# The front of a head pair: T of batch 0 ahead of the own exponents, two weight low parts in its waits

## The chip, the cores and the metric

The kernel runs on all 8 cores of one Trainium2 chip. Each core works by itself on one of four token blocks and one half of the output columns; nothing is exchanged. The metric is the device time of the slowest core in microseconds. TensorE (PE in the rows) multiplies, VectorE (DVE) and ScalarE (ACT) work on elements, GpSimd (POOL) masks, SyncE (SP) issues the loads of weights.

## What is computed

The reference is one encoder block: a gated delta rule over 8 heads in two directions, windowed attention, a gated merge and a squared-ReLU MLP. The part around the change is the delta rule's chunk work:

```python
g = jnp.cumsum(chunks(g[..., None])[..., 0], axis=-1)
decay = jnp.exp(jnp.where(incl, g[..., :, None] - g[..., None, :], -jnp.inf))
a_kk = jnp.where(strict, jnp.einsum('bhncd,bhnsd->bhncs', k_beta, k) * decay, 0.0)
t_inv = lax.linalg.triangular_solve(eye + a_kk, jnp.broadcast_to(eye, a_kk.shape),
                                    left_side=True, lower=True, unit_diagonal=True)
a_qk = jnp.einsum('bhncd,bhnsd->bhncs', q, k) * decay
```

The output o is then normalized by its root mean square, scaled by silu(z) (this is y_tok) and goes to the projections. The projection to the branch gates, h @ w_in, is independent of all this.

## The kernel before

Before the stage of interest the kernel makes adaLN sums, the normalized input and its projections, the convolution and the attention. After it come merge, output projection and MLP. All large products run in two parts: ScalarE rounds a weight piece of 128x1024 to its high part `w_hi` (L525), VectorE subtracts to get the low part `w_lo` (L933, `split_lo_piece`), and TensorE does three matmuls per piece and k (L1354 to L1356). Four buffers of each part go round, and a raw tile of two pieces is free for the next load when its second low part is made (`lo_done`; SyncE's queue waits for it at L414, in the order of one plan).

The stage of interest works through the 8 heads in four pairs (`for p in range(PAIRS)`). A pair has ten units: batch 0 is the own block, two heads by two directions (4 units), batches 1 and 2 are one head each with the three other blocks. For each unit a 128x128 triangular matrix is inverted: first T = 1 - A at the smallest block size, then six levels that double it.

The front of a pair, by engine:
- TensorE makes the decay sums of each batch in banks 2, 4 and 5 (`decay_sums`, L1557) and the grams. Later it turns (transposes) T of each batch (`turn_t`, L1614) and begins the levels (L1630, L1636).
- VectorE makes exponents: `exponents_of(p, b)` writes `amat` (L1153). For batch 0 it also writes the own exponents `a_t` (L1157), which are not part of T and are used only behind the levels (L1201). After ScalarE's exponential, `first_inverse(p, b)` makes T (L1165, L1168, L1170).
- ScalarE takes the exponentials of `amat` (L746), of `q_d` and `a_t` (L749, L750), and copies turned matrices X out of PSUM (L757).
- GpSimd masks each batch for each level (L505), behind T of that batch.

At the border to the next pair VectorE makes the output residual, `normalize(p + 1)`, waits for `o_rstd` (the root of the output norm, L812), makes y_tok (L1248), then batch 0's exponents of the next pair, low parts, and y_lo (L1254), which needs ScalarE's y_hi (L820). TensorE's `decay_sums` of batch 2 waits for y_lo, since both use bank 5.

Into all this gate rows are woven: TensorE takes 32 rows of the gate projection per pair (`gate_rows`), two rows per piece. How far the high and low parts have come at each named point of a pair is set by two tables, `HIGHS_AT` and `LOWS_AT`, counted in pieces from the pair's start; `lows_to(p, point)` makes low parts up to the table's number. A pair has 16 pieces, so 19 at "own" is piece 3 of the next pair. The order on each engine is that of the code; engines meet only through counting semaphores. One, `exponents`, is raised four times per pair, and `decays` too; the numbers that ScalarE, VectorE and TensorE wait for follow from the order in which they are raised.

## Time and profile before

| | us |
|---|---|
| median of three runs | 1268.02 |
| lowest, highest | 1265.75, 1271.26 |
| the profiled execution | 1270.48 |
| its span, slowest core (core 2) | 1268.6 |
| its span, fastest core (core 0) | 1254.5 |
| TensorE busy | 1101.6 |
| VectorE busy | 969.6 |
| ScalarE busy | 711.2 |

The four head pairs take the stretch from 523 to 856 us on core 2. A share of busy time says little here: in the stage of interest engines wait for each other in turn, so the timeline of each engine around one border is read, with the idle time that stands ahead of an instruction and what ended it. A timeline row with xN holds N instructions in one; since VectorE begins an instruction a little before the last one is out, the distance from start to start is taken as the cost of a group.

### The profile page before, as it was taken

What the parts mean: (1) busy time and instruction counts of PE and PEld (TensorE: products, weight loads), DVE (VectorE), ACT (ScalarE), POOL (GpSimd) and SP (SyncE); (2) the same over time, 40 slices, a digit from 0 to 9 for tenths busy, and PEclk for the clock granted to TensorE, in tenths of its full rate; (3) what the DMA queues carried; (4) which work ended last, traced back from release to release, by engine and by line L of the source; (5) the groups of instructions that cost most, each with busy time, mean ns of one, the idle gap of its engine ahead of it and who ended that gap; (6) DMA issues with size and microseconds to landing.
All of it is one profiled execution on the core that took longest, in us unless ns stands there. A gap on an engine that the chain in (4) does not pass through costs nothing.

```text
span 1268.6 us, 16432 instructions; the slowest of 8 cores (1254.5 to 1268.6 us)
## 1 busy us (share of the span) xinstructions
PE 1101.6 (87%) x6486; PEld 952.4 (75%) x6486; DVE 969.6 (76%) x1151; ACT 711.2 (56%) x1035; POOL 168.2 (13%) x191
## 2 busy tenths in 40 slices
PE   0330899999999999898898998989997999999998
PEld 0230678999999997797787987968775777777776
DVE  2579675889868865686787677868978889888886
ACT  0220754454444447656556566557757777777675
POOL 0000000023211112350431512500000000000000
PEclk9965799799989998899999999999998999999999
DMA  9999587599768858546355362579997899999995
GB/s 271 319 313 324 192 273 247 194 277 299 256 214 281 273 193 251 188 155 226 122 208 196 134 232 100 179 253 297 342 340 272 287 335 345 327 340 341 327 340 198
DMA packets 48316, 325.43 MB, mean 257 GB/s; under 512 B 5648, under 2 KB 6672, under 8 KB 10864
## 3 DMA queue, kind: packets, MB, share of 16 engines
q1 hardware_dynamic: 43248, 307.11, 72.4%
q0 software_dynamic: 4992, 17.27, 4.5%
q8 instruction: 51, 0.84, 0.3%
q14 instruction: 25, 0.20, 0.1%
HBM read 319.12 MB, written 5.24 MB: 256 GB/s over the span
## 4 chain that ended last, share of the span: by engine, by line
PE 57%; DMA 18%; DVE 16%; ACT 7%; issue 3%; SPq 0%; DVEq 0%; ACTq 0%; POOLq 0%
PE bank L1354 14%; PE bank L1356 14%; PE bank L1355 13%; DMA raw<-in_wstream_dram 7%; DMA raw<-in_adastream_dram 7%; DVE w_lo L933 6%; PE bank L1630 3%; PE bank L1636 3%; ACT w_hi L525 3%; DMA raw<-in_mostream_dram 3%; DVE ada_acc L911 3%; PE bank L1385 2%; PE bank L1614 2%; ACT scaled L552 1%; DMA raw_acc<-in_wstream_dram 1%
## 5 line engine op out<-in xcount | busy, mean ns | idle before, releaser
L933 DVE TENSOR_TENSOR w_lo<-raw,w_hi 128x1024 fp32r<-128x1024 f32 x276 | 330.9, 1231 | 88.5 <-ACT w_hi L525 85.8
L525 ACT ACTIVATE w_hi<-raw 128x1024 fp32r<-128x1024 f32 x276 | 283.6, 1056 | 131.6 <-DMA raw<-in_wstream_dram 91.0
L1354 PE MATMUL bank<-w_hi,h_hi 128*128 128x512 f32 x416 | 182.3, 438 | 14.7 <-DVE w_lo L933 10.9
L1354 PE MATMUL bank<-act_hi,w_hi 128*128 128x264 f32 (+1 forms) x640 | 189.0, 295 | 2.2 <-DVE w_lo L933 2.2
L1356 PE MATMUL bank<-act_lo,w_hi 128*128 128x264 f32 (+1 forms) x640 | 185.6, 290 | 0.0
L1355 PE MATMUL bank<-act_hi,w_lo 128*128 128x264 f32 (+1 forms) x640 | 185.3, 289 | 0.0
L911 DVE SCALAR_TENSOR_TENSOR ada_acc<-raw,csilu,ada_acc 128x2048 f32<-128x2048 f32 x63 | 148.0, 2349 | 34.5 <-DMA raw<-in_adastream_dram 33.1
L1355 PE MATMUL bank<-w_hi,h_lo 128*128 128x512 f32 x416 | 169.2, 407 | 0.0
L1356 PE MATMUL bank<-w_lo,h_hi 128*128 128x512 f32 x416 | 169.1, 407 | 0.0
L1354 PEld LDWEIGHTS bank<-act_hi,w_hi 128*128 128x128 f32 x640 | 126.2, 197 | 3.6 <-issue 2.8
L1355 PEld LDWEIGHTS bank<-act_hi,w_lo 128*128 128x128 f32 x640 | 126.4, 197 | 1.1 <-issue 0.3
L1356 PEld LDWEIGHTS bank<-act_lo,w_hi 128*128 128x128 f32 x640 | 125.8, 197 | 0.0
L505 POOL TENSOR_TENSOR a_lvl<-amat,joins 128x384 f32<-128x384 f32 (+1 forms) x72 | 101.5, 1431 | 132.4 <-DVE Tm L1170 84.1
L1354 PEld LDWEIGHTS bank<-w_hi,h_hi 128*128 128x128 f32 x416 | 81.6, 196 | 40.5 <-DVE w_lo L933 17.4
L1356 PEld LDWEIGHTS bank<-w_lo,h_hi 128*128 128x128 f32 x416 | 81.2, 195 | 19.9
L1355 PEld LDWEIGHTS bank<-w_hi,h_lo 128*128 128x128 f32 x416 | 81.9, 197 | 14.0 <-issue 0.2
L933 DVE TENSOR_TENSOR w_lo<-raw_acc,w_hi 128x1024 fp32r<-128x1024 f32 x66 | 78.3, 1221 | 9.4 <-ACT w_hi L525 8.6
L933 DVE TENSOR_TENSOR w_lo<-raw_late,w_hi 128x1024 fp32r<-128x1024 f32 x66 | 78.5, 1221 | 8.1 <-ACT w_hi L525 7.2
L525 ACT ACTIVATE w_hi<-raw_late 128x1024 fp32r<-128x1024 f32 x66 | 68.1, 1056 | 19.4 <-PE bank L1356 14.0
L1385 PE MATMUL bank<-ones,ada_acc 128*128 128x1 f32 x176 | 30.1, 300 | 54.5 <-DVE ada_acc L911 54.5
L525 ACT ACTIVATE w_hi<-raw_acc 128x1024 fp32r<-128x1024 f32 x66 | 67.8, 1054 | 15.3 <-PE bank L1356 8.2
L1385 PEld LDWEIGHTS bank<-ones,ada_acc 128*128 128x128 f32 x176 | 29.7, 262 | 55.3 <-DVE ada_acc L911 55.0
(296 smaller groups left out, 1987.1 us busy)
## 6 DMA issues: line engine op xcount, KB each, us to landing
raw<-in_wstream_dram SPq DMA_DIRECT2D x123, 1024.0 KB, 9.8
raw<-in_adastream_dram SPq DMA_DIRECT2D x80, 1024.0 KB, 8.9
raw_acc<-in_wstream_dram SPq DMA_DIRECT2D x25, 1024.0 KB, 16.2
raw_late<-in_wstream_dram SPq DMA_DIRECT2D x24, 1024.0 KB, 16.8
raw<-in_mostream_dram SPq DMA_DIRECT2D x15, 1024.0 KB, 14.8
raw_late<-in_mostream_dram SPq DMA_DIRECT2D x9, 1024.0 KB, 18.3
raw<-in_adalast_dram SPq DMA_DIRECT2D x8, 1024.0 KB, 5.9
raw_acc<-in_mostream_dram SPq DMA_DIRECT2D x8, 1024.0 KB, 16.2
```

Source lines behind the costliest of these rows:

```text
L505: pool.tensor_tensor(a_lvl[b][:, :, :], amat[b][:, :, :], joins[:, lvl, :].unsqueeze(1).to_broadcast([P, batch_n[b], P]), ALU.mult).then_i ...
L525: act.activation(w_hi[q % 4][:, :], raw[buffer(pos)][:, half * PIECE:(half + 1) * PIECE], ACT.Copy).then_inc(hi_done, 1)
L552: act.activation(scaled[k % 4][:, :], xs[:, k, :], ACT.Identity, bias=mod[:, SH1 + k:SH1 + k + 1], scale=gain[:, 0, k:k + 1]).then_inc(sca ...
L911: dve.scalar_tensor_tensor(out=acc[:, :], in0=src[:, :], scalar=csilu[:, m:m + 1], in1=acc[:, :], op0=ALU.mult, op1=ALU.add).then_inc(ada_ ...
L933: dve.tensor_tensor(w_lo[q % 4][:, :], raw[buffer(POS_W[w])][:, half * PIECE:(half + 1) * PIECE], w_hi[q % 4][:, :].bitcast(FP32), ALU.sub ...
L1354: pe.matmul(out, a_hi, b_hi, start=first, stop=False)
L1355: pe.matmul(out, a_lo, b_hi, start=False, stop=False)
L1356: return pe.matmul(out, a_hi, b_lo, start=False, stop=last)
L1385: last = pe.matmul(at, part(acc, j), ones[:, 0:1], start=True, stop=section < 5)
L1614: last = pe.transpose(part(bank[X_BANK[b]], i), Tm[b][:, i, :], ident[:, :])
L1630: last = pe.matmul(part(bank[Y_BANK[b]], i), a_lvl[b][:, i, :], Xm[b][:, i, :], start=True, stop=True)
L1636: last = pe.matmul(part(bank[Y_BANK[b]], i), Ym[b][:, i, :], Tm[b][:, i, :], start=True, stop=True)
```

## The change

The own exponents become a function of their own, called behind `first_inverse(p, 0)`. So `exponents` counts batch 0, batch 1, own, batch 2 in this order, where it counted batch 0, own, batch 1, batch 2; ScalarE's order and all numbers that are waited for follow. `LOWS_AT` gets a point "norm" with 18, called between `normalize(p + 1)` and the wait for `o_rstd`; "own" (19) is called ahead of the next pair's batch 0 exponents and no longer behind them. No instruction is added or taken away.

```diff
--- before.py
+++ after.py
@@ -80,7 +80,7 @@
 assert sum(n for _, n in ROWS_AT) + ROWS_FRONT == ROWS_PAIR
 
 HIGHS_AT = {"first": 5, "front": 5, **{f"lvl{lvl}": 5 + lvl for lvl in range(1, LEVELS)}, "s0v": 13, "s1r": 15, "s2r": 17, "ends": 18, "oks": 19, "own": 20}
-LOWS_AT = {"first": 3, "front": 4, **{f"lvl{lvl}": 4 + lvl for lvl in range(1, LEVELS)}, "s0v": 12, "s1r": 13, "s1v": 14, "s2r": 15, "s2v": 16, "ends": 17, "own": 19}
+LOWS_AT = {"first": 3, "front": 4, **{f"lvl{lvl}": 4 + lvl for lvl in range(1, LEVELS)}, "s0v": 12, "s1r": 13, "s1v": 14, "s2r": 15, "s2v": 16, "ends": 17, "norm": 18, "own": 19}
 
 ADA_PAIR = 5
 ADA_PAIRS = N_ADA - ADA_PAIR * HEADS // 2
@@ -742,10 +742,10 @@
         for p in range(PAIRS):
 
             for b in range(3):
-                act.wait_ge(exponents, 4 * p + (1, 3, 4)[b])
+                act.wait_ge(exponents, 4 * p + (1, 2, 4)[b])
                 act.activation(amat[b][:, :, :], amat[b][:, :, :], ACT.Exp, scale=-1.0).then_inc(decays, 1)
-                if b == 0:
-                    act.wait_ge(exponents, 4 * p + 2)
+                if b == 1:
+                    act.wait_ge(exponents, 4 * p + 3)
                     act.activation(q_d[:, :, :], bank[2][:, :].rearrange("p (c n) -> p c n", n=P), ACT.Exp)
                     act.activation(a_t[:, :, :], a_t[:, :, :], ACT.Exp).then_inc(decays, 1)
             if p == 0:
@@ -1152,14 +1152,16 @@
             for i, (j, u) in enumerate(batch_units(b)):
                 last = dve.scalar_tensor_tensor(out=amat[b][:, i, :], in0=part(bank[(2, 4, 5)[b]], i), scalar=gc_u[:, u, 2 * p + j:2 * p + j + 1], in1=keep[:, u, :], op0=ALU.subtract, op1=ALU.add)
             last.then_inc(exponents, 1)
-            if b == 0:
-                for i, (j, u) in enumerate(batch_units(0)):
-                    last = dve.scalar_tensor_tensor(out=a_t[:, i, :], in0=part(bank[2], i), scalar=gc_u[:, u, 2 * p + j:2 * p + j + 1], in1=dk[:, u, :], op0=ALU.subtract, op1=ALU.add)
-                last.then_inc(exponents, 1)
+
+        def own_exponents(p):
+
+            for i, (j, u) in enumerate(batch_units(0)):
+                last = dve.scalar_tensor_tensor(out=a_t[:, i, :], in0=part(bank[2], i), scalar=gc_u[:, u, 2 * p + j:2 * p + j + 1], in1=dk[:, u, :], op0=ALU.subtract, op1=ALU.add)
+            last.then_inc(exponents, 1)
 
         def first_inverse(p, b):
 
-            dve.wait_ge(decays, 4 * p + (1, 3, 4)[b])
+            dve.wait_ge(decays, 4 * p + (1, 2, 4)[b])
             dve.wait_ge(grams, 3 * p + 3)
             for i, (j, u) in enumerate(batch_units(b)):
                 last = dve.scalar_tensor_tensor(out=amat[b][:, i, :], in0=part(bank[(3, 0)[j]], place_of(u)), scalar=b_u[:, u, 2 * p + j:2 * p + j + 1], in1=amat[b][:, i, :], op0=ALU.mult, op1=ALU.mult)
@@ -1175,6 +1177,7 @@
         for p in range(PAIRS):
             exponents_of(p, 1)
             first_inverse(p, 0)
+            own_exponents(p)
             exponents_of(p, 2)
             lows_to(p, "first")
             first_inverse(p, 1)
@@ -1195,7 +1198,7 @@
                 if (p, lvl) == (2, 4):
                     ada_finish(4)
 
-            dve.wait_ge(decays, 4 * p + 2)
+            dve.wait_ge(decays, 4 * p + 3)
             for j in range(2):
                 at = slice(2 * j, 2 * j + 2)
                 dve.tensor_tensor(a_t[:, at, :], a_t[:, at, :], part(bank[7], 2 + j).unsqueeze(1).to_broadcast([P, 2, P]), ALU.mult)
@@ -1240,6 +1243,7 @@
             last.then_inc(ores_done, 1)
             if p < PAIRS - 1:
                 normalize(p + 1)
+            lows_to(p, "norm")
             if p == 0:
                 dve.wait_ge(onwz, 1)
             dve.wait_ge(o_rstd, p + 1)
@@ -1247,9 +1251,9 @@
                 h = 2 * p + j
                 last = dve.scalar_tensor_tensor(out=y_tok[:, j, :], in0=bank[4 + j][:, 0:P], scalar=o_ss[:, j:j + 1], in1=z_tok[:, h * P:(h + 1) * P], op0=ALU.mult, op1=ALU.mult)
             last.then_inc(o_tok, 1)
+            lows_to(p, "own")
             if p < PAIRS - 1:
                 exponents_of(p + 1, 0)
-            lows_to(p, "own")
             dve.wait_ge(o_hi, p + 1)
             dve.tensor_tensor(y_lo[:, 2 * p:2 * p + 2, :], bank[5][:, 0:2 * P].rearrange("p (c n) -> p c n", n=P), y_hi[:, 2 * p:2 * p + 2, :].bitcast(FP32), ALU.subtract).then_inc(o_lo, 1)
         lows_to(PAIRS, "front")
@@ -1615,13 +1619,13 @@
                 last.then_inc(x_turned, 1)
 
 
-            pe.wait_ge(exponents, 4 * p + 3)
+            pe.wait_ge(exponents, 4 * p + 2)
             turn_t(0, 0)
             gate_rows(2)
             pe.wait_ge(exponents, 4 * p + 4)
             turn_t(0, 1)
 
-            pe.wait_ge(decays, 4 * p + 2)
+            pe.wait_ge(decays, 4 * p + 3)
 
             def level_y(lvl, b):
                 pe.wait_ge(a_masked, at_level(p, lvl, b))
```

The first place is VectorE at the border between pair 0 and pair 1. `vdec` is y_tok's memory, `amat_142` and `amat_143` are the exponents of batches 0 and 1, `w_lo_58` and `w_lo_59` two weight low parts.

```order
 L1110 TENSOR_TENSOR qn<-q_in,nsq_q 128x256
-L1248 SCALAR_TENSOR_TENSOR vdec<-bank,o_ss,z_tok 128x128 x2
+L933 TENSOR_TENSOR w_lo_58<-raw_50,w_hi_54 128x1024
+L1252 SCALAR_TENSOR_TENSOR vdec<-bank,o_ss,z_tok 128x128 x2
+L933 TENSOR_TENSOR w_lo_59<-raw_51,w_hi_55 128x1024
 L1153 SCALAR_TENSOR_TENSOR amat_142<-bank,u_gc,keep 128x128 x4
-L1157 SCALAR_TENSOR_TENSOR a_t<-bank,u_gc,dk 128x128 x4
-L933 TENSOR_TENSOR w_lo_58<-raw_50,w_hi_54 128x1024
-L933 TENSOR_TENSOR w_lo_59<-raw_51,w_hi_55 128x1024
-L1254 TENSOR_TENSOR y_lo<-bank,y_hi 128x256
+L1258 TENSOR_TENSOR y_lo<-bank,y_hi 128x256
 L1153 SCALAR_TENSOR_TENSOR amat_143<-bank,u_gc,keep 128x128 x3
```

The two low parts now stand ahead of y_tok and behind it, and the own exponents (`a_t`) are gone from the row.

The second place is VectorE in the front of a pair (pair 0 here; the others are alike). `Tm_151` is T of batch 0, `amat_144` holds the exponents of batch 2.

```order
 L1153 SCALAR_TENSOR_TENSOR amat_142<-bank,u_gc,keep 128x128 x4
-L1157 SCALAR_TENSOR_TENSOR a_t<-bank,u_gc,dk 128x128 x4
 L1153 SCALAR_TENSOR_TENSOR amat_143<-bank,u_gc,keep 128x128 x3
-L1165 SCALAR_TENSOR_TENSOR amat_142<-bank,u_b,amat_142 128x128 x4
-L1168 TENSOR_TENSOR Tm_151<-amat_142,joins 128x512
-L1170 TENSOR_TENSOR Tm_151<-ident,Tm_151 128x512
+L1167 SCALAR_TENSOR_TENSOR amat_142<-bank,u_b,amat_142 128x128 x4
+L1170 TENSOR_TENSOR Tm_151<-amat_142,joins 128x512
+L1172 TENSOR_TENSOR Tm_151<-ident,Tm_151 128x512
+L1159 SCALAR_TENSOR_TENSOR a_t<-bank,u_gc,dk 128x128 x4
 L1153 SCALAR_TENSOR_TENSOR amat_144<-bank,u_gc,keep 128x128 x3
```

The own exponents moved behind T of batch 0; the three T instructions only carry new line numbers.

The third place is ScalarE in the front of pair 1. `q_d` and `a_t` are the own unit's decays, `Xm_154` is X of batch 0.

```order
 L820 ACTIVATE y_hi<-bank 128x256
 L746 ACTIVATE amat_142<-amat_142 128x512
+L746 ACTIVATE amat_143<-amat_143 128x384
 L749 ACTIVATE q_d<-bank 128x512
 L750 ACTIVATE a_t<-a_t 128x512
-L746 ACTIVATE amat_143<-amat_143 128x384
 L746 ACTIVATE amat_144<-amat_144 128x384
 L757 ACTIVATE Xm_154<-bank 128x512
```

The exponential of batch 1 moved ahead of the two of the own unit.

## Rows read from the trace of the kernel before

**Rows 1.** The page's first line: span of the slowest core, range of all.

```profile
span 1268.6 us, 16432 instructions; the slowest of 8 cores (1254.5 to 1268.6 us)
```

**Rows 2.** Timeline of VectorE (start, duration, instruction, [idle before]), border of pair 1; last row pair 2.

```profile
599.01 0.42 DVE L1110 TENSOR_TENSOR qn<-q_in,nsq_q 128x256 f32<-128x256 f32 x1
602.28 0.61 DVE L1248 SCALAR_TENSOR_TENSOR vdec<-bank,o_ss,z_tok 128x128 f32<-128x128 f32 x2 [2.84 <-ACT o_ss L812]
605.23 1.13 DVE L1153 SCALAR_TENSOR_TENSOR amat<-bank,u_gc,keep 128x128 f32<-128x128 f32 x4 [2.35 <-PE bank L1557]
606.27 1.12 DVE L1157 SCALAR_TENSOR_TENSOR a_t<-bank,u_gc,dk 128x128 f32<-128x128 f32 x4
607.31 2.35 DVE L933 TENSOR_TENSOR w_lo<-raw,w_hi 128x1024 fp32r<-128x1024 f32 x2
609.58 0.42 DVE L1254 TENSOR_TENSOR y_lo<-bank,y_hi 128x256 fp32r<-128x256 f32 x1
...
612.56 0.69 DVE L1170 TENSOR_TENSOR Tm<-ident,Tm 128x512 f32<-128x512 f32 x1
...
617.52 0.56 DVE L1170 TENSOR_TENSOR Tm<-ident,Tm 128x384 f32<-128x384 f32 x1
...
686.43 1.13 DVE L1153 SCALAR_TENSOR_TENSOR amat<-bank,u_gc,keep 128x128 f32<-128x128 f32 x4 [2.40 <-PE bank L1557]
```

**Rows 3.** Chain that ended last, in order of time (start, us, what), front of pair 1.

```profile
617.99 1.23 DVE w_lo L933
...
619.27 0.50 PE bank L1354
```

**Rows 4.** Timeline of ScalarE, border and front of pair 1.

```profile
595.03 1.04 ACT L525 ACTIVATE w_hi<-raw 128x1024 fp32r<-128x1024 f32 x1
597.68 1.06 ACT L525 ACTIVATE w_hi<-raw 128x1024 fp32r<-128x1024 f32 x1 [1.61 <-PE bank L1356]
...
606.34 0.38 ACT L820 ACTIVATE y_hi<-bank 128x256 fp32r<-128x256 f32 x1 [0.69 <-PE bank L1739]
...
607.92 0.62 ACT L750 ACTIVATE a_t<-a_t 128x512 f32<-128x512 f32 x1
...
614.06 0.53 ACT L746 ACTIVATE amat<-amat 128x384 f32<-128x384 f32 x1 [2.74 <-DVE amat L1153]
614.49 0.59 ACT L757 ACTIVATE Xm<-bank 128x512 f32<-128x512 f32 x1
```

**Rows 5.** Timeline of TensorE, front of pair 1.

```profile
606.73 0.47 PE L1354 MATMUL bank<-w_hi,h_hi 128*128 128x512 f32 x1
...
610.08 0.90 PE L1557 MATMUL bank<-le,u_g 128*128 128x128 f32 x6
613.40 0.63 PE L1614 MATMUL bank<-ident,Tm 128*128 128x128 f32 x4 [2.42 <-DVE Tm L1170]
...
616.13 0.52 PE L1614 MATMUL bank<-ident,Tm 128*128 128x128 f32 x3 [0.72 <-DVE Tm L1170]
```

**Rows 6.** Timeline of all engines, front of pair 0.

```profile
528.68 1.09 PE L1614 MATMUL bank<-ident,Tm 128*128 128x128 f32 x4 [4.36 <-DVE Tm L1170]
...
529.42 0.78 PE L1354 MATMUL bank<-w_hi,h_hi 128*128 128x512 f32 x1
...
530.72 0.56 DVE L1170 TENSOR_TENSOR Tm<-ident,Tm 128x384 f32<-128x384 f32 x1
...
532.13 0.84 PE L1614 MATMUL bank<-ident,Tm 128*128 128x128 f32 x3
```

**Rows 7.** TensorE by stretch: us, busy (count), granted clock, DMA share, GB/s.

```profile
528.60:531.00 2.40, 2.32 (x8) 0.50 0.00 0
694.50:696.00 1.50, 1.40 (x6) 0.50 0.00 0
```

**Rows 8.** Timeline of VectorE, y_lo of pair 3: core 0, then core 2.

```profile
841.01 0.42 DVE L1254 TENSOR_TENSOR y_lo<-bank,y_hi 128x256 fp32r<-128x256 f32 x1
...
854.00 0.42 DVE L1254 TENSOR_TENSOR y_lo<-bank,y_hi 128x256 fp32r<-128x256 f32 x1
```

**Rows 9.** Timeline of ScalarE, last level of pair 0 on core 2.

```profile
574.13 1.06 ACT L525 ACTIVATE w_hi<-raw 128x1024 fp32r<-128x1024 f32 x1 [2.77 <-DMA raw<-in_wstream_dram]
```

## The prediction

> **What bounds the kernel now.** I read the page's first lines, then the chain of work that ended last, then the timeline of each engine across one border between head pairs. The slowest core spans 1268.6 us, the fastest 1254.5 us [rows 1]. The change touches the stage from 523 to 856 us only, in which four head pairs pass. So the question is who carries the chain at the front of a pair.
>
> In the front of pair 1 it is VectorE, without a gap [rows 2, 3]. It waits 2.84 us for the root of the output norm, makes y_tok, waits 2.35 us for TensorE's decay sums, and from 605.23 on it works through: exponents of batch 0, the four own exponents (606.27 to 607.31), two weight low parts (607.31 to 609.58), y_lo, exponents of batch 1, T of batch 0 (done 612.56 + 0.69 = 613.25), exponents of batch 2, T of batch 1, T of batch 2 (done 617.52 + 0.56 = 618.08), one more low part. Only then can the gate row, for which the chain holds TensorE at 619.27, and the first level go on [rows 3]. TensorE and ScalarE wait meanwhile: TensorE 2.42 us for T of batch 0 and 0.72 us for T of batch 1 [rows 5], ScalarE 2.74 us for the exponents of batch 2 [rows 4]. Pairs 2 and 3 show the same order and the same two waits within 0.1 us of these, so one stands for three.
>
> Pair 0 has no low part in its front. There TensorE waits 4.36 us for T of batch 0, and at the half clock its two gate rows last until 532.13, past T of batch 1, which is ready at 530.72 + 0.56 = 531.28 [rows 6]. So there TensorE decides, by 0.85 us.
>
> **The low parts.** Two subtractions per pair leave the stretch behind the own exponents: 609.58 - 607.31 = 2.27 us [rows 2]. Nothing is added, they only move. The first goes behind qn, which ends at 599.01 + 0.42 = 599.43, into the 2.84 us wait. It takes half of 2.27, so 1.15 us. Its high part was made at 595.03 + 1.04 = 596.07, which leaves 3.4 us in hand [rows 4]. The second goes behind y_tok (602.28 + 0.61 = 602.89) into the 2.35 us wait and ends near 604.1, before 605.23; its high part is done at 598.74 [rows 2, 4]. Both waits keep over 1.1 us of rest, so both parts cost nothing. Without that cover each would cost up to 1.15 us. Piece order and the four buffers stay as they were. SyncE's queue only gains: the tile that the first of them completes is free some 8 us sooner, and its next load goes out sooner. In pair 3 the same two are merge weights, ahead of a stretch where TensorE sums adaLN columns; I give them zero.
>
> **y_lo becomes bound by ScalarE.** With the low parts and the own exponents gone from in front of it, y_lo would stand at 606.27, but its high half is made at 606.34 + 0.38 = 606.72 [rows 4]. With 0.1 us for the hand-over (y_tok starts about that long after the root) it starts at 606.8 instead of 609.58. That is 2.76 us sooner; the wait gives back 0.55 of the 3.31 us that leave.
>
> **T of batch 0.** It moves with y_lo: 613.25 becomes 610.5. What it needs is there: ScalarE's first exponential and the grams. TensorE's four gate rows and the decay sums of batch 2, now at 610.08, lose a short wait for a low part and the wait for y_lo, and end near 610.5, as T of batch 0 arrives [rows 5].
>
> **The own exponents.** The same four instructions, 1.04 us [rows 2], now stand behind T of batch 0 and in front of batch 2. So T of batch 1 and of batch 2 come 2.76 - 1.04 = 1.72 us sooner. It is these that feed the last low part and the first level, hence the end of the stage. The 2.76 us at batch 0 is not the gain: by the chain [rows 3] the level waits for what comes after batch 2.
>
> **ScalarE's order.** The exponential of batch 1 goes ahead and no longer stands behind those of q_d and a_t. These two (about 0.6 us each, [rows 4]) now wait for the own exponents, done at 611.5, and stand in front of the exponential of batch 2 and of the copy of X of batch 0. Worked out: 611.5 + 1.1 + 0.5 = 613.2 for the copy's start, 614.49 before [rows 4], end 613.8. TensorE reads it after it has turned batch 1, at 616.13 - 1.72 + 0.35 = 614.8 [rows 5]. One us of rest, no cost.
>
> **Pair 0.** T of batch 0 comes 1.03 us sooner, T of batch 1 and 2 as before (the own exponents only change places with it). TensorE turns batch 1 at 531.28 + 0.15 = 531.4 instead of 532.13 [rows 6], a gain of 0.7 us at most; its low clock may take a part back. I take 0.5, with 0 and 0.8 as ends.
>
> **Sum.** 3 x 1.72 + 0.5 = 5.7 us. Per front the low end is 1.3 us (the copy of X of batch 0 moves by that much, if it were to decide) and the high end 2.3 us (the whole of the low parts); the sum lies between 3.9 and 7.7.
>
> **Does it reach the end?** The levels behind the front are tied to VectorE, which runs them through with short waits, and the stage after them starts from y_lo of pair 3. Core 0 makes it at 841.01 and ends at 1254.5, 413.5 us later; core 2 at 854.00 and ends at 1268.6, 414.6 us later [rows 1, 8]. A start 13 us earlier gave an end 14 us earlier, so a shift passes whole. What does vary is a load that comes late: on core 2 a high part waits 2.77 us for its weights in pair 0 [rows 9]. That is a matter of this execution, and the change does not touch its place.
>
> The profiled execution took 1270.5 us for a span of 1268.6; the median of the runs shown is 1268.0. The span should become 1262.9, this execution 1264.8, and the median **1262.3 us**. That is 0.45% less; a measurement of this kernel can tell about 0.5% (6.3 us) from no change, so the forecast lies just inside.
>
> **Rival 1: the cover moves, no gain.** The exponents of batch 2 now come at 611.4 and need decay sums that end near 610.5. If TensorE runs its four gate rows there at the half clock, they take twice the 2.71 us of the two rows from 529.42 to 532.13 [rows 6], 5.4 us from 606.73 on [rows 5], and with the sums at twice their 0.90 us the end is near 613.9. Batch 2 would then start behind 613.25, where it starts before the change. But at that clock the kernel before would wait there too, so such a front neither gains nor loses; three of them leave 0.5 us of gain: 1267.5. For it: the clock does fall after waits, 0.50 in the fronts of pairs 0 and 2 [rows 7]. Against: those falls come behind the wait for T, and these rows lie ahead of it.
>
> **Rival 2: slower, by the clock behind a later wait.** TensorE's 2.42 and 0.72 us of waiting become about 0.1 and 1.6. If the clock now falls behind the second, it falls on the turn of batch 1 and the products of level 1 instead of on two gate rows that have room. Twice the duration on about 3 us of such products costs 3 us, less 1.72 gained: +1.3 in each front. With a fall in all three and nothing gained in pair 0: 1272. Two falls give 1268.9, so it takes three to be slower by a measurable amount. For it: [rows 7]. Against: the wait is shorter than the 2.42 us behind which it fell in one pair of three on this core, and the total of waiting falls.
>
> The Trainium skill, page "TensorE: Matmul & The Clock Gate", section on how the clock's oscillation bites, warns that waits between short bursts of matmuls bring the clock down again and again. By that rule the moved wait would bring rival 2; by the row without any fall behind the 0.72 us wait, the sum stays.
>
> **Rival 3: it gives more.** If the level's start follows T of batch 0 more than I read, or late loads on the slowest core go because a buffer is free sooner, up to 2.3 us per front and 2.8 us of [rows 9] come on top of one another: 1258 to 1261.
>
> **Rival 4: the low parts do not fit.** If a high part is late, VectorE stands in front of y_tok or the exponents and pays: at 1.15 us each, the gain drops to 3 x (1.72 - 1.15) + 0.5 = 2.2 us, 1265.8. The 3.4 us in hand speak against it.
>
> The same page says that ScalarE's queue is strictly first in, first out. By that rule alone, own exponents that come over 1 us late would hold the copy of X as well. The rows give that us of rest, and the sum keeps it.
>
> **Chances.** The forecast's mechanism 0.80, with a gain of 4 to 7.7 us; rival 1 and rival 4 together 0.10; rival 3 0.06; rival 2 0.04. The runs before lie between 1265.75 and 1271.26, so a median carries some 2 us of its own. The range takes in the low end of the sum with that spread, and most of rivals 1 and 4: 1258.5 to 1267. Faster by over 0.5%: the upper part of the sum's bounds, the spread, and rival 3, together 0.37. Slower by over 0.5%: 0.03. Within: 0.60.
>
> **What would show it.** In the trace after: the VectorE waits ahead of y_tok and the batch 0 exponents down from 2.84 and 2.35 us to about 1.7 and 1.2; y_lo behind a short wait for ScalarE; 5.3 us from the first batch 0 exponent to T of batch 0, where 8.0 stood; 11.1 us instead of 12.85 to T of batch 2; the same first level behind it. From one pair's batch 0 exponents to the next pair's, 81.2 us (605.23 to 686.43, [rows 2]) becomes 79.5. It would be wrong if VectorE shows a new wait for decay sums of batch 2 or for ScalarE's exponentials, if the level's start does not come closer to T of batch 2, or if the tail from the last y_lo is no longer 413 to 415 us.

## The result and the profile after

The changed kernel takes 1260.72 us (median of 6 runs) against 1267.05 for the kernel before beside it; the ratio is 0.9946, 95% interval 0.9932 to 0.9959. That is 0.54% less by the ratio and 6.3 us by the medians. The forecast had 1262.3, within 1258.5 to 1267. It placed the gain just inside the 0.5% that a measurement can tell from none; it came out at that line. One of the six executions (1328.27 us, four cores at a granted clock of 0.85 to 0.86) was in a slower state and is not in the ratio.

The profiled execution took 1261.26 us. The page's first line:

```profile
span 1259.5 us, 16432 instructions; the slowest of 8 cores (1243.5 to 1259.5 us)
```

It answers to [rows 1]: the slowest core is 9.1 us shorter here. Part of that is luck of one execution, so the text below counts in periods of the pairs, which repeat to 0.05 us where nothing disturbs them.

The timeline of VectorE at the border of pair 1, core 2, which answers to [rows 2] (start, duration, instruction, [idle before]); the last row is pair 2:

```profile
596.24 1.22 DVE L933 TENSOR_TENSOR w_lo<-raw,w_hi 128x1024 fp32r<-128x1024 f32 x1
599.16 0.61 DVE L1252 SCALAR_TENSOR_TENSOR vdec<-bank,o_ss,z_tok 128x128 f32<-128x128 f32 x2 [1.71 <-ACT o_ss L812]
599.69 1.22 DVE L933 TENSOR_TENSOR w_lo<-raw,w_hi 128x1024 fp32r<-128x1024 f32 x1
602.10 1.13 DVE L1153 SCALAR_TENSOR_TENSOR amat<-bank,u_gc,keep 128x128 f32<-128x128 f32 x4 [1.20 <-PE bank L1561]
603.63 0.42 DVE L1258 TENSOR_TENSOR y_lo<-bank,y_hi 128x256 fp32r<-128x256 f32 x1 [0.40 <-ACT y_hi L820]
...
606.62 0.69 DVE L1172 TENSOR_TENSOR Tm<-ident,Tm 128x512 f32<-128x512 f32 x1
607.23 1.12 DVE L1159 SCALAR_TENSOR_TENSOR a_t<-bank,u_gc,dk 128x128 f32<-128x128 f32 x4
...
612.62 0.56 DVE L1172 TENSOR_TENSOR Tm<-ident,Tm 128x384 f32<-128x384 f32 x1
...
681.54 1.13 DVE L1153 SCALAR_TENSOR_TENSOR amat<-bank,u_gc,keep 128x128 f32<-128x128 f32 x4 [1.27 <-PE bank L1561]
```

The two low parts lie in the two waits, which fell from 2.84 and 2.35 us to 1.71 and 1.20. y_lo stands behind a wait of 0.40 us for ScalarE. From the first batch 0 exponent to the end of T of batch 0 it is 606.62 + 0.69 - 602.10 = 5.21 us (8.02 before), to the end of T of batch 2 613.18 - 602.10 = 11.08 us (12.85 before). The period from pair 1 to pair 2 is 681.54 - 602.10 = 79.44 us; it was 81.20.

ScalarE and TensorE in the same front, core 2 (they answer to [rows 4, 5]), ScalarE first:

```profile
603.21 0.38 ACT L820 ACTIVATE y_hi<-bank 128x256 fp32r<-128x256 f32 x1 [0.68 <-PE bank L1743]
...
604.86 0.53 ACT L746 ACTIVATE amat<-amat 128x384 f32<-128x384 f32 x1 [0.74 <-DVE amat L1153]
608.38 0.60 ACT L749 ACTIVATE q_d<-bank 128x512 f32<-128x512 f32 x1 [3.00 <-DVE a_t L1159]
...
609.81 0.59 ACT L757 ACTIVATE Xm<-bank 128x512 f32<-128x512 f32 x1
```

```profile
606.48 0.83 PE L1561 MATMUL bank<-le,u_g 128*128 128x128 f32 x6
607.46 0.63 PE L1618 MATMUL bank<-ident,Tm 128*128 128x128 f32 x4 [0.15 <-DVE Tm L1172]
...
611.23 0.52 PE L1618 MATMUL bank<-ident,Tm 128*128 128x128 f32 x3 [1.75 <-DVE Tm L1172]
```

ScalarE's copy of X of batch 0 ends at 610.4, and TensorE reads it behind 611.6: 1.2 us of rest, where 1 us was worked out. TensorE's waits for T are 0.15 and 1.75 us, as forecast (about 0.1 and 1.6). ScalarE's exponential of `q_d` waits 3.00 us for the own exponents and is done before that copy is due. VectorE has no new wait in the front but the 0.40 us for y_hi. The chain of work that ended last goes through the same low part as in [rows 3]:

```profile
613.09 1.23 DVE w_lo L933
...
614.36 0.50 PE bank L1358
```

The same periods on all cores, from the batch 0 exponents of one pair to those of the next, in us. "Stage" is from pair 0's exponents to the last adaLN column, mean of the eight cores; "pair 0" is the least of the eight, the others are longer by TensorE's clock in its front or by a late load; "pair 2" lists every value that is no late load, and on how many cores it stands:

| kernel | pair 0 | pair 1 | pair 2 | stage |
|---|---|---|---|---|
| before | 78.2 | 81.2 | 86.3 (8) | 330.2 |
| after | 77.8 | 79.4 | 82.9 (1), 84.5 (2), 86.1 (4) | 324.9 |
| after, again | 77.8 | 79.4 | 84.5 (4), 86.1 (4) | 325.2 |

Pair 1 does what was forecast, on all cores. Pair 0 does so on five of the eight only. From batch 0's exponents to VectorE's first update of level 1 it was 12.96 to 13.88 us, by core; now it is 12.55 on five cores, 13.32 on core 0, and 14.23 and 14.56 on cores 1 and 6, where it was 13.01 and 12.96. TensorE's timeline in pair 0, level 1's first products on core 4 (12.54), then the turn of batch 1 and the same products on core 1 (14.23):

```profile
520.07 1.74 PE L1634 MATMUL bank<-Xm,a_lvl 128*128 128x128 f32 x14
...
523.95 0.87 PE L1618 MATMUL bank<-ident,Tm 128*128 128x128 f32 x3 [0.79 <-DVE Tm L1172]
524.62 3.19 PE L1634 MATMUL bank<-Xm,a_lvl 128*128 128x128 f32 x14
```

The granted clock on core 1 from 522.00 to 527.00 is 0.50. On the mean of the eight cores pair 0's front went from 13.26 to 13.11 us, a gain of 0.15. In the repeated run below it is 13.12, again with two cores of this kind.

Pair 2 does not do what was forecast: its front gained the same 1.8 us, so that 84.5 stood to be seen on all cores. Half of them show no gain, and one shows twice as much. Core 2 is the eighth: its level 4 runs like that of the core at 82.9, but ScalarE waits 2.13 us for a load in this pair, and its period is 83.7. The values lie 1.6 us apart. What makes them stands in one place, level 4 of pair 2, where TensorE makes 16 adaLN sums in one block of 32 matmuls with one column each. Three cores of the changed kernel, TensorE's timeline and VectorE's next wait, first core 1, then core 0, then core 3:

```profile
706.55 3.63 PE L1389 MATMUL bank<-ones,ada_acc 128*128 128x1 f32 x32
710.04 1.81 PE L1634 MATMUL bank<-Xm,a_lvl 128*128 128x128 f32 x14
...
713.48 0.69 DVE L1131 TENSOR_TENSOR Tm<-Tm,bank 128x512 f32<-128x512 f32 x1 [5.06 <-PE bank L1640]
...
711.36 3.63 PE L1389 MATMUL bank<-ones,ada_acc 128*128 128x1 f32 x32
714.85 2.38 PE L1634 MATMUL bank<-Xm,a_lvl 128*128 128x128 f32 x14
...
719.89 0.69 DVE L1131 TENSOR_TENSOR Tm<-Tm,bank 128x512 f32<-128x512 f32 x1 [6.66 <-PE bank L1640]
...
709.68 4.31 PE L1389 MATMUL bank<-ones,ada_acc 128*128 128x1 f32 x32
713.86 3.33 PE L1634 MATMUL bank<-Xm,a_lvl 128*128 128x128 f32 x14
```

TensorE by stretch over the same work, from the sums to the products that VectorE waits for (columns as in [rows 7], with every engine's busy time), cores 1, 0 and 3:

```profile
706.55:713.28 6.73, 6.73 (x59) 6.60 (x58) 1.87 (x3) 2.48 (x4) 2.02 (x2) 1.00 0.25 103
711.36:719.69 8.33, 8.33 (x60) 8.04 (x58) 1.87 (x3) 2.52 (x4) 2.25 (x2) 0.80 0.12 50
709.68:719.64 9.96, 9.96 (x60) 9.67 (x58) 1.87 (x3) 2.53 (x4) 2.28 (x2) 0.66 0.13 45
```

The granted clock is 1.00, 0.80 and 0.66. The same work takes 6.7, 8.3 or 10.0 us. On core 1 the clock never falls, on core 0 behind the sums, on core 3 within them. In the kernel before VectorE's wait was 6.66 us, the middle value, on every core. Core 2 has the low value here too (a wait of 5.05 us). So against the kernel before four cores lose 1.6 us in this place, two gain 1.6, and two are as before. The change thus won at the front, and in this one place it drew a lot that the kernel before did not.

### The profile page after: what moved, and what is told of

Its sections match the earlier page's. It is cut to its first block, busy times and chain, and to the rows that moved or that the text cites. A ratio compares the mean times of both kernels' runs of the same rounds, so it can differ in the third digit from the quotient of the medians.

```text
span 1259.5 us, 16432 instructions; the slowest of 8 cores (1243.5 to 1259.5 us)
## 1 busy us (share of the span) xinstructions
PE 1091.8 (87%) x6486; PEld 943.7 (75%) x6486; DVE 969.6 (77%) x1151; ACT 710.2 (56%) x1035; POOL 167.9 (13%) x191
## 3 DMA queue, kind: packets, MB, share of 16 engines
HBM read 319.12 MB, written 5.24 MB: 258 GB/s over the span
## 4 chain that ended last, share of the span: by engine, by line
PE 56%; DMA 19%; DVE 15%; ACT 7%; issue 3%; SPq 0%; DVEq 0%; ACTq 0%; POOLq 0%
PE bank L1358 14%; PE bank L1359 13%; PE bank L1360 13%; DMA raw<-in_wstream_dram 8%; DMA raw<-in_adastream_dram 7%; DVE w_lo L933 6%; ACT w_hi L525 3%; DMA raw<-in_mostream_dram 3%; PE bank L1640 3%; DVE ada_acc L911 3%; PE bank L1634 3%; PE bank L1389 2%; PE bank L1618 2%; ACT scaled L552 1%; DMA raw_acc<-in_wstream_dram 1%
## 5 line engine op out<-in xcount | busy, mean ns | idle before, releaser
L1359 PEld LDWEIGHTS bank<-w_hi,h_lo 128*128 128x128 f32 x416 | 81.3, 195 | 14.1 <-issue 0.2
```

Of the source, the lines that this page charges most:

```text
L1359: pe.matmul(out, a_lo, b_hi, start=False, stop=False)
```

## The experiments

Each comparison below is with runs of the kernel before on the same chip.

**The change once more**, for the scatter.

> The whole change once more, beside its parts on one chip. Theory: ratio to the kernel before 0.993 to 0.996, pair 1's period 79.44 us on all cores; pair 2's period on each core one of a few values some 1.6 us apart (82.9, 84.5, 86.1), by where TensorE's granted clock falls in its level 4. Rival (the scatter of pair 2 belongs to one execution): all eight cores at 84.5 us, 1.76 below before.

1260.71 us against 1267.62, ratio 0.9945 (0.9933 to 0.9958). Pair 1 is 79.43 on the cores, pair 2 falls on 84.5 and 86.1 half and half. The steps belong to the kernel, not to one execution.

**The low parts alone.** The kernel before, with this edit:

```diff
-... "ends": 17, "own": 19}
+... "ends": 17, "norm": 18, "own": 19}
...
             if p < PAIRS - 1:
                 normalize(p + 1)
+            lows_to(p, "norm")
...
             last.then_inc(o_tok, 1)
+            lows_to(p, "own")
             if p < PAIRS - 1:
                 exponents_of(p + 1, 0)
-            lows_to(p, "own")
```

> The kernel before with one part of the change: the two weight low parts stand in the waits at o_ss and o_rstd of each border; the own exponents keep their place ahead of T of batch 0. Theory (by the forecast's terms: what counts is when T of batch 2 is done, and the own exponents stand ahead of it either way): exponents of the next pair's batch 0 to T of batch 0, 1 and 2 each shorten by the two low parts, 2.27 us (8.03 to 5.76, 12.85 to 10.6), pair 1's period goes from 81.20 to 78.9 us, that is 0.5 us below the whole change (79.44), pair 0 keeps 78.3 (0.5 over the whole change). Median 1268.0 - 3 x 2.27 = 1261.2 us or 6.8 below the kernel before, so 0.5 to 1 us faster than the whole change. Rival (the early T of batch 0 is what pays, TensorE's turn of it being what waits): slower than the whole change by the 1.04 us of own exponents at each of three borders and in pair 0, median 1264 to 1265.

1259.21 us, ratio 0.9934 (0.9922 to 0.9947). VectorE at the border of pair 1, core 4; the last row is pair 2:

```profile
597.38 1.21 DVE L933 TENSOR_TENSOR w_lo<-raw,w_hi 128x1024 fp32r<-128x1024 f32 x1
599.81 1.12 DVE L1153 SCALAR_TENSOR_TENSOR amat<-bank,u_gc,keep 128x128 f32<-128x128 f32 x4 [1.21 <-PE bank L1558]
600.85 1.12 DVE L1157 SCALAR_TENSOR_TENSOR a_t<-bank,u_gc,dk 128x128 f32<-128x128 f32 x4
601.88 0.41 DVE L1255 TENSOR_TENSOR y_lo<-bank,y_hi 128x256 fp32r<-128x256 f32 x1
...
604.86 0.69 DVE L1170 TENSOR_TENSOR Tm<-ident,Tm 128x512 f32<-128x512 f32 x1
...
609.82 0.56 DVE L1170 TENSOR_TENSOR Tm<-ident,Tm 128x384 f32<-128x384 f32 x1
...
678.73 1.12 DVE L1153 SCALAR_TENSOR_TENSOR amat<-bank,u_gc,keep 128x128 f32<-128x128 f32 x4 [1.26 <-PE bank L1558]
```

The period is 678.73 - 599.81 = 78.92 us, 0.5 below the whole change. T of batch 0 comes 5.74 us behind the exponents, 0.5 later than in the whole change; T of batch 2 comes at 10.57, 0.5 earlier. The pair follows batch 2. y_lo waits for nothing: the own exponents fill the time that ScalarE needs for y_hi. So the own exponents cost less where they stood. The mean stage is 322.5 us, 2.4 below the whole change, of which the steps of pair 2 (82.4, 84.0 and 85.6) make a part. By ratio the two kernels' intervals overlap.

**The own exponents alone.** The changed kernel, with both low parts back behind batch 0's exponents (the two `lows_to` lines as before the change).

> The change without its moved low parts: the own exponents stand behind T of batch 0, both low parts stand where they were (behind the exponents of the next pair's batch 0). Theory: T of batch 0 comes 1.04 us earlier at each border (8.03 to 7.0 us behind the exponents), T of batches 1 and 2 at the same time as before (12.85 us), so the pairs 1 to 3 gain nothing, pair 1's period stays 81.2 us; pair 0, where a front without low parts waits less at T of batch 1, keeps its 0.47 us. Median 0.5 us below the kernel before (1267.5). Rival (early T of batch 0 pays): 3 x 1.04 + 0.5 = 3.6 us below, pair 1's period 80.2.

1268.12 us, ratio 1.0002 (0.9990 to 1.0013): no gain. Pair 0 has its 0.4 us (77.8) on its best cores, pair 1 is 81.2 on two cores, as the theory has it. On core 2 it is 81.35, and on the five others it is 82.0 to 82.2, so it is slower than before. TensorE's timeline there, core 1 first (81.2), then core 4 (82.1):

```profile
603.41 0.63 PE L1617 MATMUL bank<-ident,Tm 128*128 128x128 f32 x4 [1.93 <-DVE Tm L1172]
...
607.18 0.52 PE L1617 MATMUL bank<-ident,Tm 128*128 128x128 f32 x3 [1.75 <-DVE Tm L1172]
607.53 1.74 PE L1633 MATMUL bank<-Xm,a_lvl 128*128 128x128 f32 x14
```

```profile
610.37 0.63 PE L1617 MATMUL bank<-ident,Tm 128*128 128x128 f32 x4 [1.93 <-DVE Tm L1172]
...
611.31 0.61 PE L1359 MATMUL bank<-w_lo,h_hi 128*128 128x512 f32 x1
...
614.14 0.87 PE L1617 MATMUL bank<-ident,Tm 128*128 128x128 f32 x3 [0.95 <-DVE Tm L1172]
614.81 3.20 PE L1633 MATMUL bank<-Xm,a_lvl 128*128 128x128 f32 x14
```

The first products of level 1 take 3.20 us instead of 1.74, and the granted clock on core 4 is 0.50 from 611.50 to 617.80. This is rival 2's price, the turn of batch 1 and level 1's products at the low clock. But the fall does not come behind the second wait, as the rival had it: it comes in the gate rows behind the first one (1.93 us), and lasts. It costs 0.8 to 1.0 us of the period, where the rival had 3. Pair 2's front shows the same on four cores.

In the whole change the wait ahead is 0.15 us and not 1.93, and the clock held in the fronts of pairs 1 to 3 on all cores. It held there too in every other kernel below with a low part in the waits (first wait 0.79 us or less). In the two kernels with the low parts behind the exponents and the first wait at 2.42 us (the kernel before and it with the sums in four blocks) it fell in some of these fronts, without lengthening them. The one low part run differs from this one by a single low part, 0.79 us of wait against 1.93, and has no fall. So the shorter first wait goes with a clock that holds. Its length alone does not say whether the front pays: at 2.42 us it did not.

**Each part where it pays.** Own exponents behind T of batch 0 only in pair 0, where no y_lo stands in the front, ahead of it in pairs 1 to 3; low parts in the waits everywhere:

```diff
             first_inverse(p, 0)
-            own_exponents(p)
+            if own_after(p):
+                own_exponents(p)
...
                 exponents_of(p + 1, 0)
+                if not own_after(p + 1):
+                    own_exponents(p + 1)
```

Here `own_after(p)` is `int(p == 0)`, and the numbers that the engines wait for follow it.

> Each part where it pays by the theory: the own exponents behind T of batch 0 in pair 0 alone, ahead of it (as before) in pairs 1 to 3, the two low parts in the two waits at all borders. Theory: pair 0 as in the whole change (77.8 us), the others as with the low parts alone (pair 1 78.9), so 0.5 + 3 x 2.27 = 7.3 us below the kernel before, some 1.0 to 1.6 us below the whole change: about 1260 us. Rival (early T of batch 0 pays): pairs 1 to 3 lose 1.04 each against the whole change, some 3 us slower than it.

1262.86 us, ratio 0.9956 (0.9940 to 0.9973): slower than expected by some 2.5 us. Yet its periods are the expected ones, 77.8 in pair 0 at best and 78.94 in pair 1. What is against it is elsewhere. In pair 0 three cores have the low clock on level 1's first products, and the front is 13.6 us on the mean of the cores, where 12.55 stood to be seen (13.4 with the low parts alone). Pair 2 falls on 85.6 on four cores (on one with the low parts alone), and on the slowest core the stretch behind the stage takes 415.4 us where the others take 408 to 412. Whether a shift of 0.5 us in pair 0 brings the unlucky step more often, or this was scatter, these runs do not tell. The expectation erred in adding up best fronts and leaving pair 0's clock and pair 2's step out.

**One low part.** The changed kernel with its second low part back behind batch 0's exponents.

> The whole change, but the second of its two low parts stays behind the exponents of the next pair's batch 0. Theory (the forecast's third term: the second low part gives back the wait for ScalarE's high part of the outputs): VectorE's y_lo finds that high part ready (0 instead of 0.40 us), T of batch 2 comes 0.6 us later than in the whole change, pair 1's period 80.0 us against 79.44, pair 0 unchanged at 77.8; ratio to before 0.9955 to 0.9970, some 1.8 us slower than the whole change. Rival (each low part is worth its full 1.14 us wherever it stands): pair 1's period 80.6. Rival (one wait has room for one only, the second is worth nothing): 79.4.

1263.08 us, ratio 0.9953 (0.9937 to 0.9969). Pair 1 is 80.07 us, 0.63 over the whole change, and y_lo starts without a wait. The second low part is thus worth 0.6 us of its 1.14; the rest is given back at y_hi. Pair 2 is 85.15 on all eight cores, pair 1 plus 5.1, the middle step.

**The turn of the outputs first.** The changed kernel, with TensorE turning y_tok ahead of the second Gram block:

```diff
                 decay_sums(p + 1, 0)
-                gram(p + 1, 1)
             pe.wait_ge(o_tok, p + 1)
...
             if following:
+                gram(p + 1, 1)
                 decay_sums(p + 1, 1)
```

> The whole change, with TensorE turning the finished head outputs ahead of the second Gram block of the next pair (0.9 us of matmuls) instead of behind it. Theory (what VectorE waits for ahead of y_lo is ScalarE's high part, which waits for that turn): the wait of 0.40 us goes, T of batch 2 comes 0.4 us earlier, pair 1's period 79.0 us instead of 79.44. Rival (ScalarE is late for another reason, its order of work): 79.4, or over it if TensorE now waits longer for the scaled outputs and the gram comes late.

One execution, 1262.88 us, so only its periods are read: pair 1 is 79.35 us, a gain of 0.09 and not 0.4. VectorE, core 0:

```profile
602.32 0.41 DVE L1258 TENSOR_TENSOR y_lo<-bank,y_hi 128x256 fp32r<-128x256 f32 x1
603.06 0.87 DVE L1153 SCALAR_TENSOR_TENSOR amat<-bank,u_gc,keep 128x128 f32<-128x128 f32 x3 [0.33 <-PE bank L1561]
```

The wait at y_lo is gone, so its cause is confirmed. But the decay sums of batch 1 now stand behind the Gram block, and VectorE waits 0.33 us for them. Taking a wait away is worth the distance to the next one.

**The sums of pair 2 in four blocks.** The kernel before with the 16 sums cut in fours, at the ends of levels 3 and 4 and inside levels 4 and 5; the adaLN columns they feed are finished a level later:

```diff
                 gate_rows(at_point[f"lvl{lvl}"] - 1)
+                if (p, lvl) in ((2, 4), (2, 5)):
+                    ada_sum(4, 8 * (lvl - 4) + 4, 4)
                 turn_t(lvl, 2)
-                if (p, lvl) == (2, 3):
-                    ada_sum(4)
+                if (p, lvl) in ((2, 3), (2, 4)):
+                    ada_sum(4, 8 * (lvl - 3), 4)
```

> The kernel before, with the 16 one-column sums of the ada section in pair 2 (3.6 us in one block ahead of level 4) made in four blocks of four, two in level 4 and one each at the ends of levels 3 and 5; nothing else moves. Theory (in one block they make TensorE's granted clock fall, for 1.6 us of work at half clock; the 3.6 us of their own stays): pair 2's period 84.7 us instead of 86.28 on all cores, no matmul of level 4 at half clock. Rival (the 5.1 us over pair 1's period is the sums and the waits around them, not the clock): 86.3 unchanged, or more with two more places where the order is broken.

One execution, 1266.54 us: pair 2 is 84.34 to 84.39 us on every core, 1.9 less than 86.3. The granted clock on core 3 from 712.50 to 732.50 is 1.00. TensorE, core 3, the first block:

```profile
710.44 0.95 PE L1385 MATMUL bank<-ones,ada_acc 128*128 128x1 f32 x8
711.26 1.81 PE L1631 MATMUL bank<-Xm,a_lvl 128*128 128x128 f32 x14
```

Four sums at a time leave the clock up, and the products behind them keep their 1.81 us. The step is 1.6 us of the 1.9; where the other 0.3 comes from the runs do not show. The edit makes the blocks smaller and also spreads them over three levels, and no run separates the two.

**Low parts alone, and the sums in four blocks.**

> The two low parts in the waits, own exponents as in the kernel before, and the 16 sums of pair 2 in four blocks of four. Theory: pair 1's period 78.93 and pair 2's 82.4 us on every core (with the low parts alone it was 82.4, 84.0 or 85.6), so the slowest core, often one of the upper values, gains 1 to 1.6 us on the low parts alone: ratio 0.992 to 0.993, about 1258 us. Rival (the clock falls elsewhere in its place): pair 2's periods still spread by 1.6 us steps, ratio as with the low parts alone, 0.9934.

1259.10 us, ratio 0.9919 (0.9898 to 0.9940). Pair 2 is 82.05 to 82.11 on all eight cores, where it had three values. The mean stage falls from 322.5 to 320.5 us. In time the gain on the low parts alone is inside the intervals.

**The mix, and the sums in four blocks.**

> Own exponents behind T of batch 0 in pair 0 alone, the two low parts in the waits at all borders, the 16 sums of pair 2 in four blocks. Theory (the first mix was slower than the low parts alone only because pair 2 fell on the upper clock steps on four cores and loads came late on one): pair 0 77.8, pair 1 78.94, pair 2 82.1 us on every core without a late load, 0.5 us below the low parts with split sums: ratio 0.9915 or lower, about 1257 us. Rival (moving pair 0's own exponents costs something further on): slower than the low parts with split sums (0.9919) by 1 us or more, and a longer period or tail on all cores shows where.

1257.61 us, ratio 0.9926 (0.9907 to 0.9945). Pair 1 is 78.94 and pair 2 82.09 on all cores, and pair 0's front is 12.55 on all of them. Of the rival's two signs, a longer period is absent, but a longer tail is there. Behind the last y_lo it is 413.6 us or more on every core, 415.1 on the mean, where the run before has 412.5. So the mean stage, whose end lies behind that y_lo, is 320.5 as in the run before, though pair 0 is 0.9 us shorter on the mean. The next kernel has the same pair 0 and a tail of 413.6 us, and the kernel before has 413.7, so the 415.1 may be of one execution. Whether pair 0's part reaches the end stays open.

**A third low part in the waits**, on top of the kernel before it. Two stand in the wait for `o_ss`, one in the wait for the decay sums, with ScalarE making the third high part 1.3 us sooner:

```diff
-... "norm": 18, "own": 19}
+... "norm": 19, "own": 20}
...
                     k_by_token(p + 1, j)
+                gates_to(p, HIGHS_AT["own"])
                 v_by_token(p + 1, 1)
```

> The kernel of the run before, with a third low part in the waits (two in the wait for o_ss, which has 1.71 us left, one in the wait for the decay sums, 1.20 us left), ScalarE making the high part for it ahead of v by token instead of behind. Theory (a wait takes low parts until it is full, and what is then late is the next thing): the low part at the head of level 1 is gone and with it TensorE's 0.59 us wait for it, so each of the three periods 0.6 us shorter: pair 1 78.35, pair 2 81.5; ratio 0.990 or lower. Rival (full means over: the low part in the second wait starts at 600.9 by the high part, and ends behind the decay sums, so the exponents, T of all batches and the rest come later by what it overhangs): 78.9 or more, no gain.

1255.86 us, ratio 0.9908 (0.9893 to 0.9923). This is the lowest ratio of all, and its interval lies clear of the change's 0.9932 to 0.9959, but not of those of the two kernels ahead of it. VectorE, core 2:

```profile
590.96 0.61 DVE L1260 SCALAR_TENSOR_TENSOR vdec<-bank,o_ss,z_tok 128x128 f32<-128x128 f32 x2 [0.57 <-ACT o_ss L818]
592.76 1.23 DVE L940 TENSOR_TENSOR w_lo<-raw,w_hi 128x1024 fp32r<-128x1024 f32 x1 [1.20 <-ACT w_hi L531]
593.90 1.12 DVE L1160 SCALAR_TENSOR_TENSOR amat<-bank,u_gc,keep 128x128 f32<-128x128 f32 x4
...
603.97 0.56 DVE L1179 TENSOR_TENSOR Tm<-ident,Tm 128x384 f32<-128x384 f32 x1
606.76 0.69 DVE L1138 TENSOR_TENSOR Tm<-Tm,bank 128x512 f32<-128x512 f32 x1 [2.23 <-PE bank L1651]
```

The first wait has 0.57 us left; in the second the low part starts late by its high part and ends just as the exponents can start. The low part ahead of level 1 is gone. Pair 1 is 78.13 us on all cores, 0.8 less than with two. I had 0.6, for TensorE's 0.59 us wait alone.

## Why the forecast came out

- **Low parts at no cost.** Right, and shown alone: -2.27 us per front at pair 1's period (81.20 to 78.93). The waits kept 1.71 and 1.20 us, where "over 1.1" was said.
- **y_lo bound by ScalarE.** Right. The wait is 0.40 us; 0.55 was to be given back. One low part less costs 0.63, which is 1.14 less the same 0.5.
- **T of batch 0, and that batch 2 is what counts.** Right: 5.21 and 11.08 us against 5.3 and 11.1. The low parts alone bring batch 0 later and batch 2 sooner than the whole change does, and their pair is the shorter one.
- **Pair 0.** Right, or more than right, on five of eight cores: the front is 0.45 to 1.3 us shorter, and the wait that TensorE now has for T of batch 1 (0.32 to 0.40 us) shows that VectorE took over there. On two cores the low clock reached level 1's products and the front got 1.2 and 1.6 us longer. On the mean of the cores pair 0 gave 0.15 us, not 0.5; the forecast had 0 as the low end, for just this reason.
- **ScalarE's order.** Right, 1.2 us of rest.
- **The sum, 3 x 1.72 + 0.5.** Pair 1 gave 1.76. The mean stage fell by 330.18 - 324.94 = 5.24 (late loads are in both), not by 5.7. Pair 0's term was too large by 0.35, and the sum missed a term: the step at pair 2's adaLN sums, +1.6 us on half of the cores and -1.6 on two, 0.4 on the mean. The would-show list had "the same first level behind it" and went no further; the forecast took the levels as a rigid body that shifts whole. It is one in pair 1 only. Of the 1.6 us between the forecast and the measured median, 1.0 lies in the kernel before (1268.02 to 1267.05). That the rest is so small is in part luck, with two terms off and some 2 us of scatter on a median.
- **The tail.** "413 to 415 us" behind the last y_lo was read from two cores. It is 412.0 to 414.0 after. Before, three cores that the forecast did not read already stood below 413 (412.65 to 412.9), so the bound was drawn too tight. The mean over the cores went from 413.7 to 412.8, and it is 413.7 in the repeated run, so this 0.9 us is scatter.
- **The level's start.** One sign of being wrong did come, taken at its word: the level's start "does not come closer to T of batch 2". From the end of that T to the first products of Tm and Ym it was 1.99 us in the kernel before (618.08 to 620.07) and is 1.98 now (613.18 to 615.16). That is what the mechanism asks for, as the low part and the gate row between them stayed. The sign was put wrongly, and contradicts "the same first level behind it" beside it. What came closer is the level's start to batch 0's exponents, 14.84 to 13.06 us.
- **Rival 1 and rival 4** did not come. **Rival 2** did not come in pairs 1 to 3 of the whole change, for which it was priced, but its mechanism is real. It costs 0.8 to 1.0 us on five cores when the own exponents move alone, and 1.7 and 2.0 us on two cores in pair 0 of the whole change, against the cores without it. The warning in the Trainium skill, page "TensorE: Matmul & The Clock Gate", section on how the clock's oscillation bites, is that waits between short bursts of matmuls bring the clock down again and again. It fits the rows of that kernel's pair 1 (0.50 for 6 us behind a wait of 1.93 us, through one of 0.95) and of pair 0 here, and not those of the whole change's pair 1. **Rival 3**'s late loads did not go. ScalarE's waits for `raw` on core 2 in this stage (us, times, longest), before and after:

```profile
ACT w_hi L525 <- DMA raw<-in_wstream_dram: 7.6, 5, 3.3
ACT w_hi L525 <- DMA raw<-in_wstream_dram: 13.1, 6, 6.1
```

What the prediction did not see at all is a matter of parts. It priced the whole change well and never asked what each half is worth alone. The half that the title names first, T of batch 0 ahead of the own exponents, gives 0.5 us at best in pair 0 and takes 0.5 us in each of the other three. The wait for ScalarE's y_hi, which it uncovers, is 0.40 us of that. The two low parts carry all of the gain. The forecast's own terms, 2.27 for the low parts against 1.72 for all, already said so.

## What to carry to other kernels

Work that moves into a wait is worth its whole length only as long as something else covers the next wait; price each half of a combined edit alone before adding them up. Judge a reordering by the last thing the next step needs (here T of batch 2), not by the first that gets earlier. Where a kernel has a block of very short matmuls between full ones, look at the granted clock behind it on every core. Here a shift of a microsecond or two upstream went with a choice between three prices, and cutting the block in pieces and spreading them took the lottery out. A mean over the cores and a count of cores say more of such a place than its best core.

## What the runs showed of the hardware

The same 32 one-column matmuls and the products behind them took 6.7, 8.3 or 10.0 us on cores that run the same instructions in the same order. The granted clock was 1.00, 0.80 and 0.66, that is TensorE at 2.4 GHz with none, some or most of the stretch at 1.2. Kernels whose border gain was 1.1 us or less stayed on the middle value on all cores (before, own exponents alone, and one low part). Those that gained 1.76 to 2.27 scattered over two or three of the values. With blocks of eight such matmuls (0.95 us) pair 2's period was one value on all eight cores in each of the four kernels that had them: 84.4, 82.1, 82.1 and 81.3. I did not expect the price of the block to depend on an edit whose nearest change lies over 20 us ahead of it, in the pair's front. What in the shift decides it stays open.

In pair 0's front, too, the same instructions met different clocks. With T of batch 0 ahead of the own exponents (the change, its second run and the six kernels made from it that keep this order there), level 1's first products took 3.2 us and not 1.74 on 11 of 64 cores, and the front 14.2 to 14.6 us instead of 12.55. In the four kernels with the order of before it happened on none of 32. In the fronts of pairs 1 to 3, where TensorE's wait for T of batch 0 was 0.8 us or less, the granted clock stayed at 1.00 on every core in nine traces. Where it was 1.93 or 2.42 us, it fell on some.
